# Half of each expert's down product from two-part fp32r operands, in a two-layer mixture-of-experts trunk

## The diff under test

For all experts but the last of each layer, the second half (512 columns) of the down product is computed from fp32r parts: three products a chunk where one fp32 product was. ScalarE makes the high part of that half of the down weights one expert ahead, in the space of the normalisation parameters; VectorE makes the low part, in the ring slot. VectorE now writes the turned activations three times: high part, plain fp32 (for the first half), and low part, and the down product waits for the last. ScalarE copies both banks of results, one after the other; VectorE copies none. The parameters of the second normalisation are loaded after the down product of the last but one expert, since their space is in use until then.

```diff
+        d_low = [... fp32r, offset=ring_at + 4 * (i * SLOT_WORDS + KC * BLK)) for i in range(RING)]
+        d_high = [... [P, FC, BLK], fp32r, offset=lnp_at + 4 * i * FC * BLK) for i in range(2)]
...
@@ gpsimd
-                if w == 0:
-                    eng.wait_ge(S(f"x_ready{l}{w}"), NT)
-                    load_norm(l, 1)
...
+                eng.wait_ge(S(f"y_done{l}"), NE - 1)
+                load_norm(l, 1)
                 eng.wait_ge(S("placed"), l + 1)
...
@@ tensor
+                def down_split(e, b, use):
+                    for half in range(2):
+                        cols = slice(half * BLK, (half + 1) * BLK)
+                        out = bank[5 + half][0:CAP, :]
+                        if half == 1:
+                            eng.wait_ge(S("d_low"), e + (1 + (NE - 1) * l))
+                        for c in range(FC):
+                            if half == 0:
+                                mm = eng.matmul(out, hT[:, b, c, :], slot_down(use)[:, c, cols], start=(c == 0), stop=(c == FC - 1))
+                                continue
+                            high, low = d_high[b][:, c, :], d_low[use % RING][:, c, cols]
+                            eng.matmul(out, hT_high[:, b, c, :], high, start=(c == 0), stop=False)
+                            eng.matmul(out, hT_high[:, b, c, :], low, start=False, stop=False)
+                            mm = eng.matmul(out, hT_low[:, b, c, :], high, start=False, stop=(c == FC - 1))
+                    return mm
...
-                def down_of(e, b, use, loaded, reused):
+                def down_of(e, b, use, loaded, reused, split=True):
                     eng.wait_ge(S(f"d_loaded{use % RING}"), loaded)
                     eng.wait_ge(S("hT_ready"), e + 1 + NE * l)
                     if reused:
                         eng.wait_ge(S("y_act"), e + NE * l)
-                        eng.wait_ge(S("y_dve"), e + NE * l)
-                    down(b, use).then_inc(S(f"y_done{l}"), 1)
+                    (down_split(e, b, use) if split else down(b, use)).then_inc(S(f"y_done{l}"), 1)
...
@@ scalar
                 def store_rows(e, b):
-                    eng.wait_ge(S("y_dve"), e + 1 + NE * l)
                     eng.wait_ge(S("y_act"), e + 1 + NE * l)
...
+                def down_high(i, u):
+
+                    use = EXP_USE[l] + u
+                    eng.wait_ge(S(f"d_loaded{use % RING}"), 16 * i + down_count(l, u))
+                    if u >= 2:
+                        eng.wait_ge(S(f"y_done{l}"), 4 * i + u - 1)
+                    eng.copy(d_high[u % 2][:, :, :], slot_down(use)[:, :, BLK:D]).then_inc(S("d_high"), 1)
+
...
-                    eng.copy(ysb[0:CAP, b, 0:BLK], bank[5][0:CAP, :]).then_inc(S("y_act"), 1)
+                    eng.copy(ysb[0:CAP, b, 0:BLK], bank[5][0:CAP, :])
+                    eng.copy(ysb[0:CAP, b, BLK:D], bank[6][0:CAP, :]).then_inc(S("y_act"), 1)
...
                         gate_up_high(i, u + 1, 3, SPLITS)
+                        down_high(i, u)
...
@@ vector
-                def evac_hT(e, b):
+                def evac_hT(e, b, whole=False):
                     eng.wait_ge(S("hT_done"), e + 1 + NE * l)
-                    eng.tensor_copy(hT[:, b, :, :], bank[4]...).then_inc(S("hT_ready"), 1)
+                    h = bank[4][:, 0:F].rearrange("p (c n) -> p c n", c=FC)[:, :, 0:CAP]
+                    if not whole:
+                        eng.tensor_copy(hT_high[:, b, :, :], h).then_inc(S("hT_high"), 1)
+                    ins = eng.tensor_copy(hT[:, b, :, :], h)
+                    if not whole:
+                        eng.wait_ge(S("hT_high"), e + (1 + (NE - 1) * l))
+                        ins = eng.tensor_tensor(hT_low[:, b, :, :], h, hT_high[:, b, :, :], ALU.subtract)
+                    ins.then_inc(S("hT_ready"), 1)
+
+                def down_low(i, u):
+
+                    use = EXP_USE[l] + u
+                    eng.wait_ge(S("d_high"), 4 * i + (u + 1 + (NE - 1) * l))
+                    eng.tensor_tensor(d_low[use % RING][:, :, BLK:D], slot_down(use)[:, :, BLK:D],
+                                      d_high[u % 2][:, :, :], ALU.subtract).then_inc(S("d_low"), 1)
...
                         gate_up_low(i, u + 1, 3, SPLITS)
-                    if not first:
-                        started = ...
-                        evac_y(e - 1, (u - 1) % 2, ...)
+                        down_low(i, u)
```

More of the change, by code:

```diff
@@ L66, in trunk @@
         ring = sb("ring", [P, RING, SLOT_WORDS])
+        lnp_at = -(-nc.sbuf_base // 32) * 32
         lnp = sb("lnp", [P, 2, D])
@@ L183, in trunk @@
         lows = [nc.alloc_sbuf_tensor_at(f"low{i}", [P, KC, BLK], fp32r, offset=ring_at + 4 * i * SLOT_WORDS) for i in range(RING)]
+        d_low = [nc.alloc_sbuf_tensor_at(f"d_low{i}", [P, FC, D], fp32r, offset=ring_at + 4 * (i * SLOT_WORDS + KC * BLK)) for i in range(RING)]
+        d_high = [nc.alloc_sbuf_tensor_at(f"d_high{i}", [P, FC, BLK], fp32r, offset=lnp_at + 4 * i * FC * BLK) for i in range(2)]
+        hT_high = nc.alloc_sbuf_tensor_at("hT_high", [P, 2, FC, CAP], fp32r, offset=arena_at + 4 * 5632)
+        hT_low = nc.alloc_sbuf_tensor_at("hT_low", [P, 2, FC, CAP], fp32r, offset=arena_at + 4 * 9728)
         gu_low = [nc.alloc_sbuf_tensor_at(f"gu_low{i}", [P, 2, KC, F], fp32r, offset=ring_at + 4 * i * SLOT_WORDS) for i in range(RING)]
@@ L808, in _ @@
                 turn_h(1).then_inc(S("hT_done"), 1)
-                down_of(NE - 1, 1, EXP_USE[l] + NE - 1, down_count(l, NE - 1), True)
+                down_of(NE - 1, 1, EXP_USE[l] + NE - 1, down_count(l, NE - 1), True, False)
                 n_ovf = eng.value_load(ovf_id[0:1, OVF:OVF + 1], min_val=0, max_val=OVF)
@@ L813, in _ @@
                     eng.wait_ge(S("y_act"), NE + NE * l)
-                    eng.wait_ge(S("y_dve"), NE + NE * l)
                     with eng.Fori(0, OVF) as j:
@@ L1398, in evac_rows @@
                                           rows_high[:, b, 4 * half:4 * half + 4, :], ALU.subtract).then_inc(S(f"xeT_dve{l}"), 1)
-                def evac_hT(e, b):
+                def evac_hT(e, b, whole=False):
                     eng.wait_ge(S("hT_done"), e + 1 + NE * l)
-                    eng.tensor_copy(hT[:, b, :, :], bank[4][:, 0:F].rearrange("p (c n) -> p c n", c=FC)[:, :, 0:CAP]).then_inc(S("hT_ready"), 1)
+                    h = bank[4][:, 0:F].rearrange("p (c n) -> p c n", c=FC)[:, :, 0:CAP]
[11 more added lines that the diff above has]
+                                      d_high[u % 2][:, :, :], ALU.subtract).then_inc(S("d_low"), 1)
                 def times_up(e, b):
@@ L1406, in times_up @@
                     eng.tensor_tensor(hsb[0:CAP, b, :], ssb[0:CAP, b, :], bank[2 + b][0:CAP, F:2 * F], ALU.mult).then_inc(S("h_ready"), 1)
[L1408 to L1412, removed]
                 def step(i, u, first=False, last=False):
@@ L1426, in step @@
                         gate_up_low(i, u + 1, 3, SPLITS)
-                    if not first:
-                        started = not isinstance(i, int) or 4 * i + u - 1 >= 2
-                        evac_y(e - 1, (u - 1) % 2, 32 * i + 16 * ((u - 1) // 2) if started else None)
+                        down_low(i, u)
                 evac_rows(0, 0)
@@ L1438, in _ @@
                     step(NE // 4 - 2, u, last=(u == 7))
-                evac_hT(NE - 1, 1)
-                evac_y(NE - 1, 1, 16 * ((NE - 1) // 2))
+                evac_hT(NE - 1, 1, True)
                 for t in range(NT):
```

## The program it belongs to

```python
def grouped_moe(h, w_router, b_router, w_gate, w_up, w_down):
    ...
    hg = jnp.einsum('td,edf->tef', h2, w_gate)
    hu = jnp.einsum('td,edf->tef', h2, w_up)
    act = jax.nn.silu(hg) * hu * gate_dense[:, :, None].astype(h2.dtype)
    y = jnp.einsum('tef,efd->td', act, w_down)

def reference(x, ...):
    for i in range(DEPTH):
        ...
        x = layer_norm(ALPHA * x + mix, ln_gain[i, 0], ln_bias[i, 0])
        ffn = grouped_moe(x, w_router, b_router, w_gate[i], w_up[i], w_down[i])
        x = layer_norm(ALPHA * x + ffn, ln_gain[i, 1], ln_bias[i, 1])
```

## The kernel as it stood

| | us |
|---|---|
| median of 3 runs (lowest, highest) | 946.85 (946.28, 947.75) |
| the profiled execution, and its span | 946.05, 944.3 |
| TensorE busy | 892.6 (95%) |
| VectorE busy | 540.1 (57%) |
| ScalarE busy | 377.1 (40%) |
| GpSimd busy | 125.9 (13%) |
| chain that ended last: TensorE's share | 88% |
| down product, line 769: 256 recorded matmuls | 115.8 |
| high parts of gate and up weights, line 965, 1049 ns each | 127.7 |
| low parts of gate and up weights, line 1277, 1222 ns each | 151.2 |

### Its profile

How to read it: one execution, slowest core, us unless ns; L and a number is a source line. 1 busy time by engine, 2 the same in 40 slices (tenths; PEclk the granted TensorE clock), 3 DMA queues, 4 the chain that set the end, 5 groups by cost and what they waited for, 6 DMA issues and landing times.

```text
span 944.3 us, 12318 instructions
## 1 busy us (share of the span) xinstructions
PE 892.6 (95%) x4438; PEld 628.0 (67%) x4438; DVE 540.1 (57%) x1098; ACT 377.1 (40%) x755; POOL 125.9 (13%) x137
## 2 busy tenths in 40 slices
PE   5999999998999999989999999999999999999982
PEld 4887777884656656437878886887785566566530
DVE  3544886557776776475332224666356767667437
ACT  3322886001555555231132225777201355555300
POOL 2000332112010000041000001222111200100031
PEclk9999999998999999999999999999999999999997
DMA  9942000118999997663053222110117999999162
GB/s 314 359 171 89 2 2 1 41 48 326 355 388 377 394 390 271 213 222 137 0 185 129 90 90 108 49 47 23 67 45 281 313 373 384 394 378 368 34 212 89
DMA packets 49509, 183.14 MB, mean 194 GB/s; under 512 B 6496, under 2 KB 6496, under 8 KB 41264
## 3 DMA queue, kind: packets, MB, share of 16 engines
q1 hardware_dynamic: 35520, 132.34, 37.1%
q0 software_dynamic: 9200, 33.33, 10.8%
q10 hardware_dynamic: 4736, 16.78, 4.6%
HBM read 159.60 MB, written 22.84 MB: 193 GB/s over the span
## 4 chain that ended last, share of the span: by engine, by line
PE 88%; DVE 5%; DMA 3%; issue 2%; POOL 1%; ACT 1%; POOLq 0%; SPq 0%; DVEq 0%; ACTq 0%
PE bank L523 17%; PE bank L524 17%; PE bank L525 17%; PE bank L769 12%; PE bank L652 6%; PE bank L618 4%; PE bank L635 3%; PE bank L738 3%; PE bank L478 3%; PE bank L504 2%; PE bank L492 1%; PE bank L687 1%; DMA arena<-ys,pos 1%; PE bank L660 1%; DMA ring<-in_swa_w_in 1%
## 5 line engine op out<-in xcount | busy, mean ns | idle before, releaser
L1277 DVE TENSOR_TENSOR gu_low<-ring,gu_high 128x1024 fp32r<-128x1024 f32 x128 | 151.2, 1222 | 53.5 <-ACT gu_high L965 53.5
L965 ACT CAST gu_high<-ring 128x1024 fp32r<-128x1024 f32 x128 | 127.7, 1049 | 18.7 <-DVE arena L1412 17.6
L769 PE MATMUL bank<-ring,arena 128*96 128x512 f32 x256 | 115.8, 595 | 3.0 <-DVE arena L1402 1.8
L523 PE MATMUL bank<-gu_high,rows_high 128*96 128x512 f32 x256 | 112.3, 439 | 2.5 <-DVE rows_low L1396 2.5
L524 PE MATMUL bank<-gu_low,rows_high 128*96 128x512 f32 x256 | 101.0, 394 | 0.0
L525 PE MATMUL bank<-gu_high,rows_low 128*96 128x512 f32 x256 | 100.4, 392 | 0.0
L913 ACT ACTIVATE arena<-arena,nmax 128x256 f32<-128x256 f32 (+3 forms) x128 | 66.8, 522 | 31.0 <-DVE nmax L1208 20.2
L769 PEld LDWEIGHTS bank<-ring,arena 128*96 128x96 f32 x256 | 39.6, 165 | 55.5 <-issue 55.2
L523 PE MATMUL bank<-high,x_high 128*128 128x512 f32 x160 | 65.2, 408 | 6.9 <-DVE low L1104 5.4
L426 POOL TENSOR_TENSOR low<-ring,high 128x512 fp32r<-128x512 f32 x32 | 40.7, 1270 | 230.6 <-ACT high L933 230.6
L652 PE MATMUL bank<-arena 128*128 128x64 f32 x544 | 68.1, 269 | 0.2 <-ACT arena L927 0.2
(11 more groups left out here) (207 smaller groups left out, 1490.0 us busy)
## 6 DMA issues: line engine op xcount, KB each, us to landing
ring<-in_w_gate SPq DMA_DIRECT2D x32, 1024.0 KB, 12.5
ring<-in_w_up SPq DMA_DIRECT2D x32, 1024.0 KB, 14.7
ring<-in_w_down SPq DMA_DIRECT2D x32, 1024.0 KB, 14.9
ys<-arena ACTq DMA_DIRECT2D x32, 384.0 KB
ring<-in_fox_w_in SPq DMA_DIRECT2D x6, 2048.0 KB, 9.4
ring<-in_swa_w_in SPq DMA_DIRECT2D x3, 2048.0 KB, 10.6
ring<-in_swa_w_o SPq DMA_DIRECT2D x2, 2048.0 KB, 14.0
xd<-xres ACTq DMA_DIRECT2D x8, 512.0 KB, 2.6
```

Of the source, the lines that this page charges most:

```text
L523: eng.matmul(out, ah, wh, start=(c == 0), stop=False)
L769: mm = eng.matmul(bank[5 + half][0:CAP, :], hT[:, b, c, :], w[:, c, half * BLK:(half + 1) * BLK], start=(c == 0), stop=(c == FC - 1))
L965: eng.copy(gu_high[u % 2][:, :, part, :], slot_gate_up(use)[:, :, part, :]).then_inc(S("gu_high"), 1)
L1277: eng.tensor_tensor(gu_low[use % RING][:, :, part, :], slot_gate_up(use)[:, :, part, :], gu_high[u % 2][:, :, part, :], ALU.subtract).then ...
```

## A guess before measuring

TensorE was taken to bound the expert loops; a down product 0.65 us late against 0.34 saved gave +0.3 us for each of 30 experts, +9 us, plus 0.5 us after each layer's last expert: 956 us, range 949 to 962.

## Measured

Run time went up by 2.2%.

| | before | after |
|---|---|---|
| median, us (lowest, highest) | 946.57 (944.83, 947.75) | 966.95 (966.23, 968.23) |
| ratio to before, 95% interval | | 1.0219 (1.0204 to 1.0233) |
| the profiled execution, its span, us | 946.05, 944.3 | 967.06, 965.3 |
| TensorE, VectorE, ScalarE busy, us | 892.6, 540.1, 377.1 | 890.9, 564.8, 420.7 |

The change makes the kernel 20.4 us slower, 2.2%. The prediction had the direction and 956 us, with 962 as its upper bound: it saw less than half of the loss.

What follows compares the result with a forecast made beforehand.

Steps and rivals of the forecast that it cites:

- the slack: Before the down product: VectorE's activation copy is done 0.3 us before TensorE gets there, taken off the added delay.
- What bounds the stage: Expert loops: TensorE sets the time, without a gap from transposes through down product to next products, about 10.2 us an expert.
- What the products save: Down product: two of four fp32 products become fp32r triples, 0.34 us less TensorE work an expert, about 10 us in all.
- What the additions cost: Ahead of the down product: ScalarE's second result copy adds 0.35 us, VectorE's two further operations about 0.6 us.
- The first step of each layer: No term of its own; weight copy (1.05 us) and subtraction (1.2 us) were to fall mostly into ScalarE's and VectorE's waits.
- The rest: Outside the expert steps: serial copies after each layer's last expert add 0.5 us each.
- The late load of the normalisation parameters: End of each layer: the load should hide behind the last down product and the store.
- The way to the other side: Second result copy and extra VectorE operations overlap, stall under 0.2 us, about 0.15 us kept an expert, 942 us; faster 0.10.

## Looking back

### Why the prediction had the direction right and the size wrong

The main cause of the measured 20.4 us: in each expert step TensorE waits 0.75 us longer ahead of the down product. The distance from its transposes of the gathered rows to the down product is 1.68 us as a mean, where it was 0.93. The path that ends in VectorE's copy of the turned activations, and that the down product waits for, got longer at two places. Added alone to the kernel before, VectorE's three operations instead of one cost 15.2 us, ScalarE's second result copy 7.3 us, both together 22.7 us. The fp32r products give 0.32 to 0.34 us a step back, about 9 us. With the same work in another order (plain activation copy first, result copies behind the next high parts) the kernel took 940.62 us, 0.7% less than before.

The forecast was 956 us, 10 us for the change: 0.3 us for each of 30 experts and 0.5 us at the end of each layer (added to the 946.85 us before this makes 956.9). The spans differ by 21.0 us, so 11 us were missing. 3.4 of them lie in the steady expert steps (11.8 us measured, 28 x 0.3 = 8.4 said), where the slack was taken too large. 2.7 lie ahead of each layer's first down product (3.3 measured, 0.6 said), where the splitting of the down weights had been taken to cost nothing. 4.9 lie outside the expert steps (5.9 measured, 1 said). With the slack alone put right the sum would have been 960 to 961 us, still under the upper bound of 962; it took the other two to pass it.

Point by point:

- **What bounds the stage.** It was said that TensorE sets the time and goes without a gap. The trace before shows it for most steps (119.97 us busy of 120 in the first loop), and it hid how close the next limit was: in two of 26 steps (309.55 and 812.55 us) VectorE's copy ended only 0.10 us ahead of the down product, which started 0.13 and 0.25 us later than in the others. The trace also had VectorE busy right up to the activation copy in 30 of its 32 instances.
- **What the products save.** 0.34 us a step was predicted from two plain products of 0.86 us against triples of 0.69 us. Measured: 3.43 against 3.68 us from one down product to ScalarE's copy in a single step; 0.32 us as a mean, the shorter step without its longer wait (10.52 - 1.68 against 10.09 - 0.93), and 0.34 us as the difference of two kernels that both have the additions and differ in the products. Right. The Trainium skill, page "FP8 and Floating Point Precision", section "TensorE Precision Notes", says that true fp32 takes four passes through the array; the trace agrees roughly, with 0.86 us for a plain product and 0.23 us for each fp32r one, a ratio of 3.7.
- **What the additions cost.** 0.35 us for ScalarE's second copy and 0.6 us for VectorE's two further operations were predicted. The traces have 0.36 us (with the second result copy alone, the activation copy starts 6.16 us after the first result copy, against 5.80 before) and 0.53 us (the last of the three operations ends 0.53 us after the first). Right, the second a little too high.
- **The slack.** This step failed. The prediction took 0.3 us off, the time between the end of VectorE's copy and the start of the down product. But TensorE starts 0.10 to 0.24 us after the operation that releases it, 0.13 us as a mean where it waits. Before, the mean distance was 0.26 us, so that only 0.13 us was slack. With the second copy alone 0.36 us of delay became 0.24 us of step, which is nearly the same number. So the path added 0.35 + 0.53 - 0.13 = 0.75 us, not 0.65, and the net cost of a step was 0.43 us, not 0.3.
- **The first step of each layer.** This term failed too: it was put at nothing. The splitting of the down weights was said to fall into idle time. In the steady steps it does: from the transposes of the rows to the down product it is 1.68 us with it, and 1.68 us with both additions and no split. From the first silu to the first down product both engines work in a row, and the extra split (1.05 us on ScalarE, 1.2 us on VectorE) stands there ahead of the low parts of the next expert:

```profile
244.98 1.23 DVE L1304 TENSOR_TENSOR gu_low<-ring,gu_high 128x1024 fp32r<-128x1024 f32 x1 [0.52 <-ACT gu_high L983]
246.12 1.22 DVE L1442 TENSOR_TENSOR d_low<-ring,d_high 128x1024 fp32r<-128x1024 f32 x1
247.26 3.49 DVE L1304 TENSOR_TENSOR gu_low<-ring,gu_high 128x1024 fp32r<-128x1024 f32 x3
...
251.69 1.50 PE L785 MATMUL bank<-ring,arena 128*96 128x512 f32 x3 [1.46 <-DVE hT_low L1435]
```

  It cost 1.6 us in each layer, 3.3 us in all. With the two additions and no split the same stretch was 6.92 us, with the split 8.06: 1.14 us of it is the split, 0.48 the additions.
- **The rest, 5.9 us outside the expert steps, against 1 predicted.** The larger part of it goes with TensorE's clock, in places that the change doesn't touch. In the profiled execution of the changed kernel seven matmuls of the first gate and up products started 0.42 to 0.43 us apart instead of 0.23, and it took 8.25 instead of 6.65 us up to the first silu. The granted clock was 0.76 at 234 to 238 us and 0.63 at 238 to 240, against 1.00 before, though TensorE had been idle just as long ahead of these products (1.23 us, before 1.24). The final mix, in which TensorE adds up the experts' gathered results, shows it in the windows (PE busy is the first figure, PEclk the granted clock, before and then after):

```profile
912.60:915.00 2.40, 2.32 (x6) 1.16 (x7) 0.33 (x1) 0.00 (x0) 1.79 (x3) 1.00 0.89 265
```

```profile
932.00:934.50 2.50, 2.50 (x4) 1.12 (x5) 0.00 (x0) 0.00 (x0) 1.89 (x3) 0.58 0.84 247
```

  TensorE had been idle for 1.86 us before that and kept the full 2.4 GHz; after, it had been idle for 2.33 us and started the mix at close to 1.2 GHz, and 24 matmuls took 12.23 instead of 10.54 us. The Trainium skill, page "TensorE: Matmul & The Clock Gate", section "What's actually happening", calls the throttled clock the default that activity releases; these rows agree. With only the plain copy moved first the idle time was 1.81 us and the mix took 10.54 us; with the result copies moved, and with both moves, it was 2.79 and 2.39 us, and the mix took 12.23 again. That the change made the idle time longer isn't shown, since most of it is the gather's landing; 0.4 us a layer is the serial copy after the last expert. The 2.1 us between layer 0's last down product and layer 1's first silu stay unexplained in part: the granted clock was 0.91 in the last 40 us of that stretch, against 0.96 before, but with both moves it was 0.96 as well and the stretch still took 351.4 us, against 350.5 before. Whether the change brings the lower clock about stays open.
- **The late load of the normalisation parameters** was issued at 402.5 and 403.1 us in layer 0 and landed 5.0 and 7.1 us later, by 410.2 us; TensorE started the mix at 420.0 us, when the gather had landed. There it was off the path, as predicted.
- **The way to the other side** was named as an overlap that keeps the stall under 0.2 us, with 942 us. It didn't happen in the changed kernel. With the plain activation copy first and the result copies late there was no added stall, and the kernel took 940.62 us, so the number was fair for that case.

### What to carry to other kernels

Measure slack to the earliest point at which the waiting engine could have started, with the release latency that the same trace shows for it (here 0.10 to 0.24 us), and not from the end of the operation to the start of the next. On a loop that closes over several engines a short operation ahead of the signal costs its full length in every turn once the slack is gone: signal what the first consumer needs first, and put the rest behind. Before a step that splits operands to save TensorE passes, order the helpers' work so that what doesn't feed the next product (result copies, stores) comes last. Price the first turn of such a loop by itself: work that hides in idle time later can stand on the path there.

### What the runs showed of the hardware

- Three VectorE operations of 0.35 us each take 0.88 us in a row: starts lie 0.26 to 0.27 us apart (335.38, 335.64, 335.91), and the wait for its own semaphore between the first and the third added nothing that shows. With the wait directly behind the operation waited for, the next start came 0.38 us after instead (337.15 to 337.53 in the kernel with the plain copy first and the result copies late).
- TensorE starts 0.10 to 0.24 us after the end of the VectorE operation that it waits for, 0.13 us as a mean (0.14 with ScalarE's second copy alone, 0.13 with the plain copy moved first).
- The last layer's mix began after 1.61 to 1.86 us of idle time in five kernels and took 10.54 us each time; in the three others it began after 2.33 to 2.79 us and took 12.23 us.
- The length of the idle time alone doesn't tell whether the clock falls. After 1.23 us of it the changed kernel's first gate and up products ran at a granted clock of 0.63 to 0.76, after 1.24 us the same products before ran at 1.00. With the result copies late, layer 1's first down product came after 1.49 us and ran at 0.56 to 0.76, layer 0's after 1.46 us and at 1.00.
